# Chunked-attention scores on TensorE: contracting over 64 partitions of one half of the array instead of 128 with zeros

## The chip, the cores and the metric

The kernel runs on all 8 NeuronCores of one Trainium2 chip, two sequences per core, with no exchange between cores. The metric is the device time of the slowest core, in microseconds (us). Kernels are compared on the same chip.

## The reference

Two layers over a residual stream `h` of 2048 frames x 1024 features, 16 sequences. In each layer, with `x = RMSNorm(h)` and one combined projection `z = x @ w_in`, two mixers run side by side:

```python
# mixer A: 8 heads of 64; each 64-frame chunk attends to itself and the 8 chunks before it
s = einsum('bnqhd,bnkhd->bhnqk', qc, kb) * 64 ** -0.5
o_a = softmax(s + bias[rel], over valid keys) @ vb
# mixer B: multi-head latent attention, 4 heads, block-causal over all chunks before
o_b = mla_attention(c_q, c_kv, k_rope, ...)
h = h + concat(o_a * silu(gate_a), o_b * silu(gate_b)) @ w_out
h = h + (p[i] @ w_pe) * sigmoid(RMSNorm(h) @ w_pg + b_pg)
```

and a last RMSNorm after the second layer. The change is in the first line alone: the scores of mixer A, whose sum runs over the 64 features of a head.

## The kernel before, in words

A core works on 8 slices `n` of 512 frames per layer (4 of each sequence; `t` is a slice's place in its sequence). For each slice `S1` projects: it makes queries, keys, values and gates of both mixers from the normalised slice. `T` is the attention of the slice. After all 8 slices, `OP` and `PLE` apply the output projection and the embedding gate. Activations lie with features on the partitions and frames along the free dimension.

**Heads of mixer A.** Two heads share a tile of 128 partitions: tile `c` holds head `2c` in partitions 0 to 63 and head `2c+1` in 64 to 127. The keys `KA` are stored so, both heads in one 128-partition tile. The queries `QA` (view `qav[:, c, par, :]`) are stored once per head: for `par` 0 the lower 64 partitions hold the head's queries and the upper 64 hold zeros, for `par` 1 the other way round (L939, L940 fill the halves with queries). The zeros are written once per layer by `pads` (L1293, L1294), on GpSimd. A score matmul contracts over all 128 partitions, and the zeros take the other head out of the sum.

**Units of `T`.** A unit is one tile of scores: for A a head and one of 5 groups of key blocks (4 groups where `t` is 0), for B a head and a key block. `a_scores` issues one or two matmuls into one of two PSUM banks (512 columns in all; less in some groups where `t` is 0), `a_exp` an exponential on ScalarE and a multiplication by the bias on VectorE, `a_pv` the products with the values, each of 65 columns. B has two matmuls of up to 512 columns per score tile and products of 129 columns. Two units of A are followed by one of B until A has run out. The loop of `T` issues the scores two units ahead of the exponential.

**What sets the order.** Every operation is recorded by a helper and has the helper's line in the profile: L351 is a matmul (`mm`), L355 an f32 matmul (`mm4`), L359 a transpose (`tr`), L363 a ScalarE activation, L369, L382, L386 and L389 VectorE (or GpSimd) operations, L392 a memset, L396 a DMA. So rows are told apart by tile names: `sb_qa,sb_ka` are the scores of A, `sb_va,sb_pt` its products with the values, `sb_qb,sb_ckt` the scores of B, `sb_ckvt,sb_pt` the products of B, `sb_hb,sb_w` projections, `sb_pt` the exponentials. A list scheduler (`arrange`) puts all operations in order before the program is built, with one cost per operation, taken for a matmul from its columns alone; the attention `T` goes first, and projections of the next slice fill TensorE's gaps. On the chip each engine runs its list in that order and waits by semaphores.

Of the kernel before, what the change touches and what calls it, by code (L numbers as in the profile page):

```python
# [299 lines left out]
def fsize(ap):  # L300
    n = 1
    for s, c in list(ap.ap)[1:]:
        n *= c
    return n


def build_program(taps=()):
# [36 lines left out]
    def SB(name, shape, dt):  # L344
        cnt[0] += 1
        return top.enter_context(nc.sbuf_tensor(f"sb{cnt[0]}_{name}", shape, dt))

    def mm(out, lhsT, rhs, start, stop, reads, writes, last, skip=False):
        n = fsize(out)
        c = 0.003 + n / 2256 if n >= 256 else 0.03 + n * 0.00052  # L350
        S.op("pe", lambda h: h.matmul(out, lhsT=lhsT, rhs=rhs, start=start, stop=stop, skip_group_check=skip),  # L351
             reads=reads, writes=writes, inc=last, cost=c)
# [38 lines left out]
    def MEMSET(ap, val, reads, writes, eng="pool"):  # L391
        S.op(eng, lambda h: h.memset(ap, val), reads=reads, writes=writes, cost=0.15 + fsize(ap) * 0.0006)  # L392
# [12 lines left out]
    with top:  # L405
        PSA = top.enter_context(nc.psum_tensor("psa", [128, 8 * 512], F32))
        PS = [PSA[:, i * 512:(i + 1) * 512] for i in range(8)]
        PSB = [PSA[:, i * 512:(i + 1) * 512].bitcast(BF16) for i in range(8)]
        PR = [Region(f"ps{i}") for i in range(8)]
# [13 lines left out]
        KA = SB("ka", [128, 4096], BF16)  # L423
        ka_r = [Region(f"ka{i}") for i in range(2)]
        QA = SB("qa", [128, 4096], BF16)
        qa_r = Region("qa")
# [34 lines left out]
        par = SB("par", [128, 79], F32)  # L461
# [335 lines left out]
        qav = QA[:, :].rearrange("p (c k t) -> p c k t", c=4, k=2)  # L797
# [156 lines left out]
        def T(l, n):  # L954
# [9 lines left out]
            for i in range(3):  # L964
                tl = []
# [9 lines left out]
            def a_scores(hh, ti):  # L975
                bk = SB2.next()
                c, par = hh // 2, hh % 2
                tl = tiles[ti]
                for (j, q0, q1) in tl:
                    sl = cur if j >= 0 else prev  # L980
                    jj = j % 4
                    mm(PS[bk][:, q0 * 128:q1 * 128], KA[:, sl * 2048 + c * 512 + jj * 128:sl * 2048 + c * 512 + (jj + 1) * 128],
                       qav[:, c, par, q0 * 128:q1 * 128], True, True, [ka_r[sl], qa_r], [PR[bk]], (j, q0, q1) == tl[-1])
                return bk

            def a_exp(hh, ti, bk, pi):
# [99 lines left out]
            def scores(u):  # L1086
                return a_scores(u[1], u[2]) if u[0] == "a" else b_scores(u[1], u[2])
# [8 lines left out]
            for k in range(nu + 16):  # L1096
# [4 lines left out]
                kind, hh, j, lastu = units[k]  # L1101
# [183 lines left out]
        def pads(l):  # L1285
            S.at("Z")
            if l == 0:
                S.need("init")
            else:
                S.need(f"Q_{l - 1}_7")  # L1290
                S.join(hown_r[0], hx_r[0])
                S.join(hown_r[1], hx_r[1])
            MEMSET(qav[64:128, :, 0, :], 0.0, [], [qa_r])  # L1293
            MEMSET(qav[0:64, :, 1, :], 0.0, [], [qa_r])  # L1294
            for i in range(2):
                for hh in range(4):
                    h0 = 64 if hh % 2 == 0 else 0
                    MEMSET(QB[h0:h0 + 64, i * 4096 + 2048 + hh * 512:i * 4096 + 2048 + (hh + 1) * 512], 0.0, [], [qb_r[i]])
            for i in range(2):
                MEMSET(VA[:, i, :, :], 1.0, [], [va_r[i]])  # L1300
            if l == 0:
                MEMSET(CKV[:, :, 128:130], 1.0, [], ckv_r)
            S.flag(f"Z{l}")

        load_w1(0, ("x0",))
        prep_rope()
        prep_e(0, ("W0",))
        pads(0)
        for l in range(2):
            if l > 0:  # L1310
                load_w1(l, (f"W2_{l - 1}",))
                prep_e(l, (f"T_{l - 1}_7",))
                pads(l)
                S.at("P")
                S.need(f"OPs_{l - 1}_7")
            for n in range(NG):
                if l == 0:
                    x_norm(n)
                else:
                    x_load(l, n)  # L1320
                S1(l, n)
                T(l, n)
            phase2_loads(l)
            if l == 0:
                for n in range(0, NG, 2):
                    OP(l, n)
                    OP(l, n + 1)
                    PLE(l, n)
                    PLE(l, n + 1)
            else:  # L1330
                OP(l, 0)
                for n in range(1, NG):
                    OP(l, n)
                    PLE(l, n - 1)
                PLE(l, 7)
# [59 lines left out]
```

How the kernel before makes its waits and increments, by code:

```python
                def body(h, ops=ops):  # L277
                    for fn, waits, incd in ops:
                        for (k, v) in waits:
                            h.wait_ge(sems[k], v)
                        if fn is None:
                            continue
                        ins = fn(h)
                        if incd is not None:
                            ins.then_inc(sems[incd[0]], incd[1])
```

## Time and profile before

| what | value |
|---|---|
| time, median of 2 runs | 2323.75 us (2322.31 and 2325.19) |
| profiled execution, span of the slowest core | 2313.7 us (cores: 2304.7 to 2313.7) |
| TensorE matmuls busy | 2062.2 us, 89% of the span |
| ScalarE busy | 1275.5 us, 55% |
| VectorE busy | 1249.8 us, 54% |
| GpSimd busy | 177.3 us, 8% |
| mean granted TensorE clock | 0.974 to 0.978 |

The span runs from the first to the last instruction of a core; the page gives no other time for the profiled execution. The median of the runs is 10.05 us above that span. A matmul's row shows `128*128`, the size of the part of the array that the instruction uses, then the shape of its output. A matmul's busy time contains the time from its last column to its end, in which the next one already streams; so the sum of such rows is more than the engine's own time, and the step from start to start is what one matmul costs in a stream.

### The profile page before, as it was taken

To read this page: it belongs to the slowest core of one execution; us is meant where nothing else is said; L and a number is where in the kernel's file an instruction comes from. 1 tells how busy PE (TensorE), PEld (TensorE's weight loads), DVE (VectorE), ACT (ScalarE), POOL (GpSimd) and SP (SyncE) were. 2 spreads that over 40 slices of the span, in tenths; PEclk is the share of its full clock that TensorE was granted. 3 is DMA by queue.
4 is the path that set the end of the run, shared out by engine and by line. 5 is a ranking of instruction groups with operands and counts; after the bars stand their busy time and mean duration, and the time that the engine had idled before them with its cause. 6 is when DMAs were issued, how large, how long until landed. Compare 5 with 4: busy or idle time off the path is not lost.

```text
span 2313.7 us, 45897 instructions; the slowest of 8 cores (2304.7 to 2313.7 us)
## 1 busy us (share of the span) xinstructions
PE 2062.2 (89%) x14260; PEld 1019.9 (44%) x14532; DVE 1249.8 (54%) x2629; ACT 1275.5 (55%) x2333; POOL 177.3 (8%) x504
## 2 busy tenths in 40 slices
PE   4589899999889899999979888899988999999996
PEld 2134545454444445444434444445444444544443
DVE  4264645535463443665574564644466454367777
ACT  2254756665465667556533463747346375755554
POOL 4000000000000110000020000000001000000000
PEclk9799999998999999999999999999999999999998
DMA  8351312212122455655341120111112223544522
GB/s 170 101 161 48 95 65 72 69 47 74 42 74 56 76 111 154 194 152 165 114 155 45 48 63 30 55 39 41 35 55 63 49 67 95 146 110 141 160 87 78
DMA packets 108282, 208.42 MB, mean 90 GB/s; under 512 B 12188, under 2 KB 29328, under 8 KB 105488
## 3 DMA queue, kind: packets, MB, share of 16 engines
q1 hardware_dynamic: 99120, 177.68, 24.4%
q0 software_dynamic: 8928, 27.79, 7.3%
q8 instruction: 126, 2.06, 0.4%
q14 instruction: 108, 0.88, 0.1%
HBM read 181.18 MB, written 52.03 MB: 101 GB/s over the span
## 4 chain that ended last, share of the span: by engine, by line
PE 72%; DVE 8%; issue 7%; ACT 6%; DMA 4%; POOL 1%; SPq 0%; DVEq 0%; ACTq 0%; POOLq 0%
PE psa L351 70%; ACT sb_pt L363 4%; PE psa L359 2%; PE psa L355 1%; ACT sb_onb L363 1%; DVE sb_pt L382 1%; DVE sb_mx L382 1%; POOL sb_rwc L369 1%; DMA sb_hb<-w_out 1%; DMA ropes<-sb_ckt 1%; DVE sb_sc L369 1%; DVE sb_hb L382 1%; DVE sb_pt L369 1%; DVE sb_qb L369 1%; DMA sb_sc<-mixd 0%
## 5 line engine op out<-in xcount | busy, mean ns | idle before, releaser
L363 ACT ACTIVATE sb_pt<-psa 128x512 bf16<-128x512 f32 (+3 forms) x1248 | 653.9, 548 | 181.2 <-PE psa L351 145.3
L351 PE MATMUL psa<-sb_hb,sb_w 128*128 128x512 bf16 x2474 | 611.3, 384 | 34.6 <-DVE sb_sg L382 19.7
L351 PEld LDWEIGHTS psa<-sb_hb,sb_w 128*128 128x128 bf16 x2560 | 240.8, 98 | 293.4 <-issue 69.8
L351 PE MATMUL psa<-sb_qb,sb_ckt 128*128 128x512 bf16 (+3 forms) x1212 | 332.7, 347 | 15.9 <-ACT sb_pt L363 9.3
L351 PE MATMUL psa<-sb_ckvt,sb_pt 128*128 128x129 bf16 x2176 | 241.7, 221 | 5.7 <-POOL sb_pt L392 2.8
L369 DVE TENSOR_TENSOR sb_pt<-sb_pt,sb_eb 128x384 bf16<-128x384 bf16 (+2 forms) x608 | 172.4, 294 | 132.0 <-ACT sb_pt L363 125.8
L351 PE MATMUL psa<-sb_qa,sb_ka 128*128 128x256 bf16 (+3 forms) x866 | 213.8, 299 | 30.9 <-ACT sb_pt L363 22.5
L351 PEld LDWEIGHTS psa<-sb_ckvt,sb_pt 128*128 128x128 bf16 x2176 | 164.0, 98 | 88.8 <-issue 12.5
L351 PE MATMUL psa<-sb_w,sb_hb 128*128 128x512 bf16 x760 | 181.5, 384 | 13.4 <-DVE sb_sc L369 10.8
L351 PE MATMUL psa<-sb_va,sb_pt 128*128 128x65 bf16 x2240 | 158.2, 195 | 12.8 <-DVE sb_ona L369 3.4
L351 PEld LDWEIGHTS psa<-sb_va,sb_pt 128*128 128x128 bf16 x2240 | 118.2, 98 | 111.4 <-issue 90.9
L363 ACT ACTIVATE sb_sc<-psa 128x512 f32<-128x512 f32 x161 | 95.8, 596 | 112.7 <-PE psa L351 110.8
L389 DVE RECIPROCAL sb_rcp<-psa 128x2 f32<-128x2 f32 (+1 forms) x256 | 43.2, 173 | 185.8 <-PE psa L351 184.0
L363 ACT ACTIVATE sb_qa<-psa 64x512 bf16<-64x512 f32 x64 | 37.8, 591 | 177.6 <-PE psa L351 175.4
L382 DVE SCALAR_TENSOR_TENSOR sb_mx<-psa,sb_sg 128x512 bf16<-128x512 f32 (+1 forms) x128 | 88.2, 689 | 77.5 <-PE psa L351 72.2
L351 PEld LDWEIGHTS psa<-sb_qa,sb_ka 128*128 128x128 bf16 x896 | 74.4, 97 | 125.6 <-issue 108.0
L382 DVE SCALAR_TENSOR_TENSOR sb_sg<-sb_sc,psa 128x512 bf16<-128x512 f32 x128 | 87.8, 686 | 75.9 <-ACT sb_sc L363 67.3
L351 PEld LDWEIGHTS psa<-sb_qb,sb_ckt 128*128 128x128 bf16 x1280 | 92.6, 97 | 62.3 <-issue 44.8
L386 DVE CAST sb_ka<-psa 128x512 bf16<-128x512 f32 x64 | 44.3, 691 | 138.7 <-PE psa L351 131.8
L369 POOL TENSOR_TENSOR sb_rwc<-sb_rcs,sb_nhalf 128x4 f32<-128x4 f32 (+1 forms) x38 | 47.9, 1262 | 905.6 <-DVE sb_rcs L378 833.7
L363 ACT ACTIVATE sb_pt<-sb_pt,sb_par 128x512 f32<-128x512 f32 x128 | 92.2, 720 | 43.2 <-DVE sb_pt L369 36.3
L392 POOL MEMSET sb_pt<- 64x64 bf16 x352 | 51.4, 146 | 782.7 <-ACT sb_pt L363 424.4
(154 smaller groups left out, 2636.3 us busy)
## 6 DMA issues: line engine op xcount, KB each, us to landing
sb_xs<-x SPq DMA_DIRECT2D x112, 256.0 KB, 3.5
mixd<-sb_mx SPq DMA_DIRECT2D x128, 128.0 KB, 2.0
sb_xs<-h SPq DMA_DIRECT2D x56, 256.0 KB, 3.3
sb_w<-w_in POOLq DMA_DIRECT2D x24, 512.0 KB, 9.8
sb_rb<-rows SPq DMA_DIRECT2D x38, 256.0 KB, 3.6
sb_cs<-ropes SPq DMA_DIRECT2D x32, 256.0 KB
sb_w<-h SPq DMA_DIRECT2D x32, 256.0 KB, 5.4
y<-sb_w SPq DMA_DIRECT2D x32, 256.0 KB, 2.3
```

What stands on the lines that cost most here:

```text
L351: S.op("pe", lambda h: h.matmul(out, lhsT=lhsT, rhs=rhs, start=start, stop=stop, skip_group_check=skip), reads=reads, writes=writes, inc=l ...
L355: S.op("pe", lambda h: h.matmul(out, lhsT=lhsT, rhs=rhs, start=True, stop=True), reads=reads, writes=writes, inc=last, cost=0.31)
L359: S.op("pe", lambda h: h.transpose(out, in_, ident), reads=reads, writes=writes, inc=last, cost=0.097)
L363: S.op("act", lambda h: h.activation(out=out, in_=in_, func=func, **kw), reads=reads, writes=writes, cost=c)
L369: S.op(eng, lambda h: h.tensor_tensor(out=out, in0=in0, in1=in1, op=op), reads=reads, writes=writes, cost=dvec(fsize(out), half) if eng == ...
L382: S.op("dve", lambda h: h.scalar_tensor_tensor(out=out, in0=in0, scalar=scalar, in1=in1, op0=op0, op1=op1), reads=reads, writes=writes, co ...
L386: S.op(eng, lambda h: h.tensor_copy(out, in_), reads=reads, writes=writes, cost=dvec(fsize(out), half))
L389: S.op("dve", lambda h: h.reciprocal(out=out, in_=in_), reads=reads, writes=writes, cost=0.18)
L392: S.op(eng, lambda h: h.memset(ap, val), reads=reads, writes=writes, cost=0.15 + fsize(ap) * 0.0006)
```

## The change

The score matmuls of mixer A take only the 64 partitions of their head from `KA` and from the queries: partitions 0 to 63 for even heads, 64 to 127 for odd ones. The two memsets per layer that wrote the zeros are gone. Nothing else is touched: layout, buffers, banks and waits are the same.

```diff
                     sl = cur if j >= 0 else prev
                     jj = j % 4
-                    mm(PS[bk][:, q0 * 128:q1 * 128], KA[:, sl * 2048 + c * 512 + jj * 128:sl * 2048 + c * 512 + (jj + 1) * 128],
-                       qav[:, c, par, q0 * 128:q1 * 128], True, True, [ka_r[sl], qa_r], [PR[bk]], (j, q0, q1) == tl[-1])
+                    p0, p1 = par * 64, par * 64 + 64
+                    mm(PS[bk][:, q0 * 128:q1 * 128], KA[p0:p1, sl * 2048 + c * 512 + jj * 128:sl * 2048 + c * 512 + (jj + 1) * 128],
+                       qav[p0:p1, c, par, q0 * 128:q1 * 128], True, True, [ka_r[sl], qa_r], [PR[bk]], (j, q0, q1) == tl[-1])
                 return bk
```

```diff
-            MEMSET(qav[64:128, :, 0, :], 0.0, [], [qa_r])
-            MEMSET(qav[0:64, :, 1, :], 0.0, [], [qa_r])
             for i in range(2):
                 for hh in range(4):
```

In the built program of the change the 896 score matmuls of A carry the array part 64x128, at row 0 or at row 64; all other matmuls keep 128x128. The order of TensorE, VectorE, ScalarE and of the DMA queue of SP is the same before and after. A piece of TensorE's list in the attention of slice 3 of the first layer (the same in both kernels), where scores of A (`sb_qa,sb_ka`) stand between products and projections:

```order
L351 MATMUL psa<-sb_qa,sb_ka 128x384
L351 MATMUL psa<-sb_qa,sb_ka 128x128
L351 MATMUL psa<-sb_ckvt,sb_pt 128x129 x4
L351 MATMUL psa<-sb_qb,sb_ckt 128x512 x2
L351 MATMUL psa<-sb_va,sb_pt 128x65 x4
L351 MATMUL psa<-sb_qa,sb_ka 128x512
L351 MATMUL psa<-sb_va,sb_pt 128x65 x4
L351 MATMUL psa<-sb_hb,sb_w 128x512
L351 MATMUL psa<-sb_qa,sb_ka 128x512
L351 MATMUL psa<-sb_ckvt,sb_pt 128x129 x4
```

In this piece the list goes from scores of A to other matmuls and back three times. Over the whole list the 896 score matmuls stand in 603 unbroken stretches, each with other matmuls before and behind it. In 4 places two neighbouring score matmuls are of different halves.

GpSimd's list loses two rows, once at the start of each layer:

```order
 L369 TENSOR_TENSOR sb_rcs<-sb_rcs,sb_nhalf 128x4
 L396 DMA sb_w<-w_in 128x2048 x7
-L392 MEMSET sb_qa 64x4x512 x2
 L392 MEMSET sb_qb 64x512 x8
 L392 MEMSET sb_va 128x2080 x2
```

The memsets of `sb_qb` and `sb_va` that stood behind them move up.

## Rows read from the trace of the kernel before

**Rows 1.** All cores: span and mean granted clock.
```profile
core 0: 2313.7 us, clock 0.974
...
die 0 (median of its cores): 2312.4 us, clock 0.975
die 1 (median of its cores): 2307.0 us, clock 0.976
```

**Rows 2.** The page: the chain that ended last, shares of the span by engine.
```profile
PE 72%; DVE 8%; issue 7%; ACT 6%; DMA 4%; POOL 1%; SPq 0%; DVEq 0%; ACTq 0%; POOLq 0%
```

**Rows 3.** Windows: span, busy time (instructions) per engine, clock; the attention of both layers.
```profile
120.00:870.00 750.00, 677.94 (x5033) 348.79 (x5126) 383.63 (x930) 439.63 (x845) 53.74 (x200) 0.97 0.28 76
1200.00:1975.00 775.00, 691.63 (x4930) 350.29 (x5022) 407.00 (x953) 410.21 (x786) 51.84 (x191) 0.98 0.20 56
```

**Rows 4.** TensorE's groups by shape: count, busy us, mean ns, idle before, releaser.
```profile
L351 PE MATMUL psa<-sb_hb,sb_w 128*128 128x512 bf16 x2474 | 611.3, 384 | 34.6 <-DVE sb_sg L382 19.7 <-DVE sb_rcs L378 3.6 <-DVE sb_hb L382 2.7
...
L351 PE MATMUL psa<-sb_va,sb_pt 128*128 128x65 bf16 x2240 | 158.2, 195 | 12.8 <-DVE sb_ona L369 3.4 <-DVE sb_pt L369 3.1 <-POOL sb_pt L392 0.8
...
L351 PE MATMUL psa<-sb_qa,sb_ka 128*128 128x512 bf16 x194 | 74.4, 383 | 7.7 <-ACT sb_pt L363 5.9
```

**Rows 5.** The chain by time, first attention: its longest piece of TensorE.
```profile
194.99 10.80 PE psa L351 x49
```

**Rows 6.** TensorE's timeline: start, us, line, tiles, shape, count, idle before.
```profile
250.08 0.28 PE L351 MATMUL psa<-sb_va,sb_pt 128*128 128x65 bf16 x4
250.20 0.38 PE L351 MATMUL psa<-sb_qa,sb_ka 128*128 128x512 bf16 x1
250.42 0.28 PE L351 MATMUL psa<-sb_va,sb_pt 128*128 128x65 bf16 x4
```

**Rows 7.** TensorE's groups of weight loads by shape.
```profile
L351 PEld LDWEIGHTS psa<-sb_qa,sb_ka 128*128 128x128 bf16 x896 | 74.4, 97 | 125.6 <-issue 108.0
```

**Rows 8.** Timeline of a score matmul after a wait: its matmul row, its load row.
```profile
218.91 0.38 PE L351 MATMUL psa<-sb_qa,sb_ka 128*128 128x384 bf16 x2 [0.18 <-ACT sb_pt L363]
...
218.88 0.13 PEld L351 LDWEIGHTS psa<-sb_qa,sb_ka 128*128 128x128 bf16 x2 [0.65 <-issue]
```

**Rows 9.** Waits of TensorE, whole span: total us, times, longest.
```profile
PE psa L351 <- ACT sb_pt L363: 33.5, 97, 1.1
```

**Rows 10.** The score tile: until when its engine sat idle before it.
```profile
  ACT sb_pt L363: 22.5, 59
```

**Rows 11.** The page: the exponentials of both mixers.
```profile
L363 ACT ACTIVATE sb_pt<-psa 128x512 bf16<-128x512 f32 (+3 forms) x1248 | 653.9, 548 | 181.2 <-PE psa L351 145.3
```

**Rows 12.** The chain by line within the first, then the second attention window.
```profile
by line: PE psa L351 72.4%; issue 6.7%; ACT sb_pt L363 5.6%; PE psa L359 2.1%; POOL sb_rwc L369 1.5%; DMA sb_sc<-mixd 1.4%; DVE sb_mx L382 1.4%; DMA sb_hb<-w_out 0.9%; DVE sb_sc L369 0.9%; PE psa L355 0.8%; DMA sb_xs<-x 0.6%; DVE sb_pt L369
...
by line: PE psa L351 70.4%; issue 8.0%; ACT sb_pt L363 5.3%; DMA sb_hb<-w_out 2.0%; PE psa L359 1.8%; DVE sb_sc L369 1.6%; POOL sb_rwc L369 1.5%; DVE sb_mx L382 1.1%; DVE sb_hb L382 1.1%; DMA sb_sc<-rows 0.9%; DVE sb_qb L369 0.9%; PE psa L3
```

**Rows 13.** GpSimd's timeline: the memsets at the start of each layer.
```profile
27.07 3.72 POOL L392 MEMSET sb_qa<- 64x2048 bf16 x2
...
1194.14 3.72 POOL L392 MEMSET sb_qa<- 64x2048 bf16 x2
1197.97 4.98 POOL L392 MEMSET sb_qb<- 64x512 bf16 x8
```

**Rows 14.** ScalarE's timeline: the first write of the second layer into `sb_qb`.
```profile
1204.12 0.60 ACT L363 ACTIVATE sb_qb<-psa 128x512 bf16<-128x512 f32 x1 [4.84 <-PE psa L351]
```

**Rows 15.** GpSimd's timeline, first layer: the next operations after the memsets.
```profile
41.42 1.71 POOL L369 TENSOR_TENSOR sb_rcs<-sb_rcs,sb_nhalf 128x8 f32<-128x8 f32 x1 [0.74 <-DVE sb_rcs L378]
```

**Rows 16.** Windows: a stretch at the lower of the clock's levels.
```profile
60.00:80.00 20.00, 2.40 (x8) 0.78 (x8) 4.00 (x6) 0.60 (x1) 0.00 (x0) 0.50 0.44 107
```

## The prediction

> **What bounds the kernel now.** I read the cores first: all eight agree within half a percent, at a mean granted clock of 0.975 or close to it [rows 1], so one core stands for all. Then the chain that ended last: TensorE holds 72% of it, no other engine over 8% [rows 2]. Then the windows of the two stretches in which the score matmuls of mixer A stand, 120 to 870 and 1200 to 1975 us: 1525 us together, TensorE busy 677.94 + 691.63 = 1369.6 us (90%), ScalarE 850 us (56%), VectorE 791 us (52%) [rows 3]. Within these stretches the chain is again TensorE's: 72.4 + 2.1 + 0.8 = 75% in the first, 70.4 + 1.8 = 72% in the second, with the exponentials at 5 to 6% [rows 12]. The reader is to see that TensorE is not quite saturated, but that what is added to its stream in the attention mostly lengthens the kernel.
>
> **What a matmul costs there.** 49 matmuls of 512 columns in one piece of the chain took 10.80 us [rows 5], and one by itself has a row of 384 ns [rows 4]; so the step in a stream is (10.80 - 0.38) / 48 = 0.217 us, and 0.384 - 0.217 = 0.167 us is the tail between the last column and the end, in which the next matmul already streams. The rows of the place that the change touches show exactly this: products start at 250.08, the score matmul 0.12 later at 250.20, while the products' rows last until 250.36; the next products start at 250.42, 0.22 after the score matmul, though its row lasts until 250.58 [rows 6]. Both tails are hidden, at the way into the score matmul and at the way out. Four products of 65 columns take 0.12 us of the stream, so a unit of A is some 0.22 + 0.12 = 0.34 us of TensorE. Its exponential is 0.55 us on ScalarE [rows 11], but TensorE has B and the projections to do besides, and that is why it is the bound.
>
> **The change, part by part.**
>
> *The matmuls themselves: 0.* There are 896 before and after, with the same columns; a row's time goes by its columns (384 ns at 512 columns, 195 at 65 [rows 4]), and the columns stay. The weight loads stay 896 as well, 97 ns each beside the running matmul [rows 7]. No row shows a load or a matmul of 64 partitions; I bound a change of their own duration by nothing on both sides, since the number of columns sets all rows that there are.
>
> *Halves side by side: 0.* Two matmuls in different halves of the array could run at once. The order has 4 places where two such are neighbours; if each hid one of 0.217 us whole, the gain would be 0.9 us.
>
> *The way from one array part to the other: the term that decides.* In the kernel before every matmul row reads 128*128; nothing ever changes the part. Now the list has 603 stretches of score matmuls on a half between matmuls on the whole array, so 2 x 603 = 1206 changes. No row shows the price of one. From below it is nothing: a stream with new weights for every matmul has a step of 0.217 us, and the tail costs nothing in it. Below nothing I exclude, as the sum of columns does not fall. From above, the array must be empty before its part changes, and the new weights may only then go in: the tail of 0.167 us, plus the 0.03 us by which a load runs ahead of its matmul after a wait (218.88 to 218.91 [rows 8]), together 0.197 us. Between these lie two readings: the weights wait for the stream alone and a whole load of 0.097 us shows [rows 7], or the results wait too, 0.167 us. The nearest rows are these two, and I take the middle, 0.13 us per change, an estimate: 1206 x 0.13 = 157 us of TensorE's time.
>
> The Trainium skill, "TensorEngine Tiling (Array Packing)", section Tiling Modes, says that a change of the tiling mode drains TensorE; it names no time. No run here shows it yet. By that rule the tail of 0.167 us would be the price, 201 us in all; the same page's table of theoretical speedup promises up to 2x for contractions of at most 64, which would need the neighbours of different halves that this order does not have.
>
> *How much of it lies on the path.* The chain in the attention is TensorE's for about 0.75 of the time [rows 12]. TensorE waits for an exponential 97 times for 33.5 us in all [rows 9], and 59 of those, 22.5 us, stand before a score matmul [rows 10]: only there does a change fall into an existing wait, 59 of 603. The other idle time of the stretches, up to 1525 - 1370 = 155 us, can soak up some of the delay later on, where TensorE waits for something that is not delayed with it. 155 us is about as much as the whole added 157, but most of it follows TensorE's own work by way of ScalarE and would move with it. I take 0.75: 157 x 0.75 = 118 us. ScalarE and VectorE run at 56% and 52% and do not become the bound. A later score tile makes its exponential later, which makes the products two units on later; with two score banks the loop is already written for that, so I add nothing.
>
> *The memsets that go: 0.* Two per layer, 3.72 us a pair [rows 13]. In the first layer the next operation of GpSimd that others need starts at 41.42, after 0.74 us of idle time that VectorE ends [rows 15], so the memsets are covered. In the second the memsets of the second query buffer follow until 1202.95, and the first write into that buffer comes at 1204.12, released by TensorE [rows 13, 14]. If that cover failed, 2 x 3.7 = 7.4 us is the most that could be gained.
>
> **Sum.** The profiled span is 2313.7 us and the median of the runs is 10 us above it, which I take as a constant around the span. 2313.7 + 118 = 2432 us of span, so a time of 2323.75 + 118 = 2442 us, 5.1% more.
>
> **The rivals.**
>
> *A. The change of part costs nothing, or next to it.* This is the other side: not slower. The weights for the other part go in behind the running matmul, as all weights do now, and the streams follow at their columns' pace. For it speaks that every hand-over in the rows, whatever the tiles and shapes, hides tail and load; against it, that none of these rows changes the part, and that sums that pass through 128 rows cannot mix with sums that end after 64. The time would be 2324 us, or 2317 with the memsets' gain. It decides below 46.5 / (1206 x 0.75) = 0.051 us per change: from there on the result is within 2%.
>
> *B. The full price, nothing hidden but what stands in front of a wait.* 0.197 us per change, with a share of 0.85 on the path: 1206 x 0.197 x 0.85 = 202 us, time 2526 us. For it speaks the 90% of TensorE and the few waits at the changes [rows 3, 10]; against it, the 155 us of idle time.
>
> *C. A price is there, but the idle time takes it.* At 0.097 us the sum is 117 us, and if two thirds vanish in the 155 us of idle time, 39 us are left: 2363 us, within 2%. For it speaks that ScalarE's exponentials of 0.55 us pace the units of A by themselves [rows 11]; against it, that the chain names them for only 5 to 6% [rows 12].
>
> *D. The clock follows.* With gaps at every change TensorE is less busy, and the granted clock, 0.97 and 0.98 in the attention, could fall for stretches to the lower level, 0.50, as it did around 60 to 80 us where TensorE had 2.4 us of work in 20 [rows 3, 16]. The new gaps are short and between them work goes on, so I give it little; if a tenth of the 1525 us ran at the lower level, TensorE's 137 us of work there would double, and the time would go beyond 2550 us.
>
> *E. Faster.* It would need the granted clock to rise in the attention to 1.00, at most 0.025 x 1525 = 38 us, with a free change of part and the memsets' 7: 2279 us, just under 2%. Nothing in the rows promises both.
>
> *F. The change does not do what it says.* The built program has 64x128 on all 896, so the rows should; if they still read 128*128, A's time holds.
>
> **How the numbers follow.** My forecast, slower with a price around 0.1 to 0.17 us per change, has a chance of 0.53, B 0.13, D 0.03: slower by over 2% in all 0.69. A has 0.17, C 0.08, F 0.01, together 0.26 for no difference. E and whatever I do not see leave 0.05 for faster. About 2% is what a measurement of this kernel tells from no change. The predicted time is the forecast's, 2442 us. The range goes from 2320, which takes in A and C, to 2530, B's end; outside lie D, E and the part of A with the memsets' gain. The forecast alone would have 2390 to 2490.
>
> **What would show it.** In the trace after, the rows of the score matmuls should read 64*128, 896 of them with the same columns. In the timeline the step from a product group to a score matmul and from the score matmul to the next group should be longer than 0.12 and 0.22 us by the price of a change; by their difference the price is read directly. TensorE's busy time should rise or its idle time before `sb_qa`, `sb_va` and `sb_ckvt` rows should, and the two attention stretches should grow by some 60 us each while the stretches without attention stay. The prediction is wrong if these steps keep their length (A), if they grow and the stretches do not (C), if the granted clock in the attention leaves 0.97 (D), or if the growth of the stretches is far from 0.75 of 1206 times the price.

## The result, and the profile after

The changed kernel takes 2365.28 us (2362.11 to 2368.45) against 2323.75: a ratio of 1.0176, 95% interval [1.013, 1.0223]. In a second set of runs, with more rounds (e13 below), the ratio was 1.0193 [1.0178, 1.0209], 45 us. So it is slower, by a little less than 2%. I had forecast 118 us more; 42 to 45 came.

The page of the kernel after: the engines' busy time, then the chain that ended last, by engine.

```profile
PE 2164.3 (92%) x14532; PEld 1016.6 (43%) x14532; DVE 1251.4 (53%) x2629; ACT 1281.7 (54%) x2333; POOL 170.1 (7%) x500
...
PE 80%; DVE 7%; issue 5%; DMA 3%; ACT 3%; POOL 1%; SPq 0%; DVEq 0%; ACTq 0%; POOLq 0%
```

TensorE's share of the chain rose from 72% [rows 2] to 80%; the busy time of every other engine moved by less than 8 us. The record shown has all 14532 matmuls of the program, but the one of the kernel before is of core 0 and has 14260: 272 rows are missing, so its busy times are a little short, and a hole reads as a wait. Six of its eight cores have complete records. On these TensorE's share before is 75 to 77%, on the complete ones after 79 to 80%. The windows after, from the first to the last score matmul of each layer and between them (core 5, columns as in [rows 3]):

```profile
110.40:889.60 779.20, 726.46 (x5101) 345.97 (x5100) 382.83 (x925) 440.04 (x841) 53.51 (x199) 0.95 0.28 72
889.60:1266.50 376.90, 359.73 (x2195) 158.68 (x2192) 216.11 (x350) 207.98 (x343) 25.93 (x42) 0.97 0.48 145
1266.50:2024.60 758.10, 706.70 (x4917) 338.30 (x4916) 386.62 (x920) 408.57 (x778) 45.60 (x184) 0.98 0.18 54
```

The same stretches of the kernel before (core 0):

```profile
120.00:865.30 745.30, 674.65 (x5003) 346.90 (x5096) 381.63 (x925) 436.62 (x840) 53.60 (x199) 0.97 0.28 75
865.30:1240.00 374.70, 352.77 (x2156) 158.33 (x2199) 216.23 (x351) 208.57 (x344) 29.55 (x44) 0.99 0.49 148
1240.00:1977.40 737.40, 663.80 (x4826) 340.33 (x4917) 385.37 (x920) 404.98 (x778) 45.70 (x184) 0.99 0.19 55
```

The two attention stretches grew by 34 and 21 us on these cores, the stretch between them by 2. As the median of all eight cores, the two attention stretches together went from 1481 to 1530 us, +48 (+46 in the second set); the rest is the same within 2 us. So all that the change costs lies where the score matmuls stand.

TensorE's groups after, the score matmuls by shape (columns as in [rows 4]):

```profile
L351 PE MATMUL psa<-sb_qa,sb_ka 64*128 64x512 bf16 x224 | 88.8, 396 | 5.3 <-ACT sb_pt L363 4.9
...
L351 PE MATMUL psa<-sb_qa,sb_ka 64*128 64x128 bf16 x224 | 49.6, 222 | 6.8 <-ACT sb_pt L363 4.5
```

They read 64*128, and their own time is close to before (383 ns at 512 columns [rows 4]). What is new is seen in the steps. TensorE's timeline (core 5), then its weight loads:

```profile
211.61 0.38 PE L351 MATMUL psa<-sb_hb,sb_w 128*128 128x512 bf16 x1
211.93 0.39 PE L351 MATMUL psa<-sb_qa,sb_ka 64*128 64x512 bf16 x1
212.24 0.40 PE L351 MATMUL psa<-sb_ckvt,sb_pt 128*128 128x129 bf16 x4
...
211.92 0.09 PEld L351 LDWEIGHTS psa<-sb_qa,sb_ka 64*128 64x128 bf16 x1 [0.24 <-issue]
212.24 0.11 PEld L351 LDWEIGHTS psa<-sb_ckvt,sb_pt 128*128 128x128 bf16 x2 [0.23 <-issue]
```

A projection matmul of 512 columns starts at 211.61, and the score matmul 0.32 later, not 0.22; the products follow 0.31 after that, not 0.22. Nothing is waited for at either place. The loads explain it. In a stream of 512 columns a load starts 214 ns before its matmul, at the start of the stream ahead of it (median of the rows before). At a change it starts 91 to 102 ns after the last column (the start of the row ahead plus its columns at 2.4 GHz), and the matmul 4 ns behind the load's start. So the load itself does not get longer (92 to 96 ns); it is held back. Over all rows of all eight cores at the full clock, the median step from a product of 65 columns to a score matmul is 126 ns where it was 29 to 38, from a projection matmul to a score matmul 312 instead of 216 to 218, and from a score matmul of 512, 256 or 128 columns to the next matmul of the whole array 319, 202 and 148, where a stream needs 215, 109 and 55. So **a change of the array part costs 0.093 to 0.104 us**, with little regard to what stands before it; 1206 of them are some 112 us at 0.093. Of these 112 us only 42 to 48 arrived.

The waits of TensorE for exponentials after, the row that answers to [rows 9], and behind it the row of core 1 of the kernel before, whose record is complete:

```profile
PE psa L351 <- ACT sb_pt L363: 19.8, 46, 1.1
...
PE psa L351 <- ACT sb_pt L363: 25.6, 76, 1.1
```

The 97 waits of 33.5 us in [rows 9] are core 0's, with its holes. The complete records before have 73 to 76 waits of 25.6 to 27.3 us, so these rows lost some 6 us. And the chain by line in the first attention, the row that answers to the first of [rows 12], then that of core 1 before:

```profile
by line: PE psa L351 81.7%; issue 4.2%; PE psa L359 2.4%; ACT sb_pt L363 2.2%; POOL sb_rwc L369 1.5%; DVE sb_mx L382 1.3%; DMA sb_xs<-x 1.0%; DMA sb_sc<-rows 0.7%; PE psa L355 0.7%; DVE sb_sc L369 0.7%; DVE sb_qb L369 0.6%; DVE sb_rcp L389 
...
by line: PE psa L351 75.1%; issue 5.9%; ACT sb_pt L363 4.3%; PE psa L359 2.4%; POOL sb_rwc L369 1.5%; DVE sb_mx L382 1.4%; DMA sb_xs<-x 1.2%; PE psa L355 0.9%; DVE sb_sc L369 0.9%; DVE sb_hb L382 0.8%; DMA sb_sc<-rows 0.6%; DVE sb_pt L369 0
```

The exponentials' share fell from 5.6% (4.0 to 4.8% on the complete records) to 2.2% (2.1 to 2.7%). The delay was partly put into waits that were there. One place shows it without any sum: from a score matmul of B with 512 columns to a score matmul of A behind it, the median step was 513 ns before, 297 more than a stream needs. After, with a change of the part in it, it is 452.

### The profile page after: what moved, and what is told of

Read it like the earlier page. It is cut to its first block, busy times and chain, and to the rows that moved or that the text cites. A ratio compares the mean times of both kernels' runs of the same rounds, so it can differ in the third digit from the quotient of the medians.

```text
span 2360.6 us, 46169 instructions; the slowest of 8 cores (2347.8 to 2360.6 us)
## 1 busy us (share of the span) xinstructions
PE 2164.3 (92%) x14532; PEld 1016.6 (43%) x14532; DVE 1251.4 (53%) x2629; ACT 1281.7 (54%) x2333; POOL 170.1 (7%) x500
## 4 chain that ended last, share of the span: by engine, by line
PE 80%; DVE 7%; issue 5%; DMA 3%; ACT 3%; POOL 1%; SPq 0%; DVEq 0%; ACTq 0%; POOLq 0%
PE psa L351 77%; PE psa L359 2%; ACT sb_pt L363 2%; PE psa L355 1%; DVE sb_mx L382 1%; POOL sb_rwc L369 1%; DVE sb_pt L382 1%; ACT sb_onb L363 1%; DMA ropes<-sb_ckt 1%; DVE sb_sc L369 1%; DVE sb_hb L382 1%; DVE sb_qb L369 1%; DMA sb_sc<-rows 0%; SPq L396 0%; DMA sb_hb<-w_out 0%
## 5 line engine op out<-in xcount | busy, mean ns | idle before, releaser
L351 PE MATMUL psa<-sb_hb,sb_w 128*128 128x512 bf16 x2560 | 628.5, 384 | 25.8 <-DVE sb_sg L382 19.8
L351 PEld LDWEIGHTS psa<-sb_hb,sb_w 128*128 128x128 bf16 x2560 | 233.6, 98 | 314.1 <-issue 94.0
L351 PE MATMUL psa<-sb_qb,sb_ckt 128*128 128x512 bf16 (+3 forms) x1280 | 353.2, 353 | 6.5 <-ACT sb_pt L363 4.4
L351 PE MATMUL psa<-sb_qa,sb_ka 64*128 64x256 bf16 (+3 forms) x896 | 232.6, 309 | 19.5 <-ACT sb_pt L363 15.1
L351 PEld LDWEIGHTS psa<-sb_ckvt,sb_pt 128*128 128x128 bf16 x2176 | 152.9, 98 | 114.9 <-issue 55.3
L351 PEld LDWEIGHTS psa<-sb_va,sb_pt 128*128 128x128 bf16 x2240 | 123.8, 100 | 100.7 <-issue 70.5
L351 PEld LDWEIGHTS psa<-sb_qa,sb_ka 64*128 64x128 bf16 x896 | 65.9, 94 | 154.1 <-issue 134.6
L351 PEld LDWEIGHTS psa<-sb_qb,sb_ckt 128*128 128x128 bf16 x1280 | 98.0, 98 | 48.9 <-issue 28.0
L351 PEld LDWEIGHTS psa<-sb_w,sb_hb 128*128 128x128 bf16 x768 | 71.3, 99 | 93.7 <-issue 25.9
```

## The experiments

The first theory (slack): every change costs 0.093 us, and waits of the attention take back the larger part. Its first rival: a change costs only a third of that on average, all of it on the path. A third reading came up on the way, the granted clock.

**e3, the price in another stage.** In the output projection of the kernel before:

```diff
-                    mm(PS[bk], wo_ap(kc, fc), mxin(hb, kc), kc == 0, kc == 7, ...)
+                    rr = 64 if kc % 2 else 128
+                    mm(PS[bk], wo_ap(kc, fc)[0:rr], mxin(hb, kc)[0:rr], kc == 0, kc == 7, ...)
```

> The kernel before, attention untouched; in the output projection every second of the 8 matmuls of a sum contracts over the lower 64 partitions only (half of those products are left out of the sum). Same matmuls, same columns, 1024 changes of the array part in a stage where TensorE has few waits. Theory of slack: nearly the whole price shows, 1024 x 0.095 = 97 us times 0.8 to 1.0, so 78 to 97 us, ratio 1.034 to 1.042. Rival of the small price: 1024 x 0.034 = 35 us, ratio 1.015.

Measured: 1.0407 [1.0382, 1.0432], 95 us. That is 0.092 us per change, and all of it on the path. The small price falls. Two windows of e3, the one from the last score matmul of the first layer to the first of the second, and the one behind the last (core 1):

```profile
866.50:1291.60 425.10, 405.80 (x2191) 162.08 (x2192) 216.64 (x350) 208.53 (x343) 29.53 (x44) 0.98 0.43 131
...
2031.90:2414.40 382.50, 361.66 (x2033) 150.77 (x2030) 222.63 (x358) 197.12 (x322) 22.26 (x36) 0.98 0.33 104
```

They grew from 374.7 and 336.3 us by 50 and 46, each with some 510 changes; the attention kept its length. TensorE stands still in these two stretches too, 70 us before and 68 in e3 by the count of steps that is explained further down. So these waits took nothing back: idle time alone does not hide a delay.

**e4 and e12, a half without many changes.** In e4 all eight matmuls of a sum use `[0:64]`. In e12 two sums are built in turn, the base for e11.

> As e3, but all 8 matmuls of a sum contract over the lower 64 partitions (half of the sum is left out): 1024 matmuls on a half, and only 298 changes of the part. Theory of slack (the change of part costs, not the half itself): 298 x 0.095 = 28 us at most, 20 to 28 us, ratio 1.009 to 1.012, well under e3. Small price: 10 us, ratio 1.004. Rival, that a matmul on a half is itself slower: as much as e3 or twice as much, ratio 1.03 and more.

e4 has no comparison that stands: its runs spread from 2348 to 2399 us, and in the profiled one cores 1, 3 and 4 had a granted clock of 0.946 to 0.947. Its fastest run, 2348, is close to the 2350 of e12, in which the question was put again.

> As e11 in the same order, but both sums over the lower 64 partitions (half of each sum is left out). 1024 matmuls on one half, 292 changes of the part. If only the change of the part costs: 292 x 0.093 = 27 us at most, 18 to 27 us, ratio 1.008 to 1.012. If a matmul on a half is itself slower: more than that.

Measured: 1.0109 [1.0079, 1.0139], 25 us: 0.087 us for each of the 292 changes. A matmul on a half has the step of one on the whole array (216 ns at 512 columns in its rows). The half is free; the change is not. Of the 25 us up to 7 can be the clock's: in the two stretches of the projections the lower level lasted 48 us against 33 before.

**e11, two halves in turn.**

```diff
+                    for kc in range(8):
+                        for f in (fc, fc + 1):
+                            r0 = 64 * (f % 2)          # e12: r0 = 0
+                            mm(PS[pair[f]], wo_ap(kc, f)[r0:r0 + 64], mxin(hb, kc)[r0:r0 + 64], ...)
```

> The kernel before, attention untouched; in the output projection two sums are built at a time, matmul by matmul in turn, one over the lower 64 partitions and one over the upper 64, into two banks (the other half of each sum is left out). 835 neighbours of different halves, 292 changes of the array part. Theory that halves run side by side when they are neighbours: 1024 matmuls of 0.216 us take down to half, against e12 60 to 110 us less. Rival, they take turns: as e12, give or take 5 us. Rival, a change of half costs like a change of the part: 835 x 0.093 = 78 us more than e12.

Measured: 1.0032 [1.0015, 1.005], 18 us less than e12. The mechanism is there, the gain is not. TensorE's timeline of the output projection in e11 (core 3):

```profile
902.42 0.60 PE L351 MATMUL psa<-sb_sc,sb_hb 64*128 64x512 bf16 x4
903.82 0.61 PE L351 MATMUL psa<-sb_sc,sb_hb 64*128 64x512 bf16 x4
...
910.82 1.40 PE L351 MATMUL psa<-sb_sc,sb_hb 64*128 64x512 bf16 x6 [0.51 <-DVE sb_ka L369]
```

Four matmuls of 512 columns take 0.60 us, what two take on one half: neighbours of different halves start 3 or 4 ns apart, and a pair has a step of 216 ns, that of one matmul alone. The Trainium skill, "TensorE: Matmul & The Clock Gate", section Part 3: Packing small matmuls, has neighbouring row tiles start about 4 ns apart; these rows agree. The order of the change has 4 such neighbours.

TensorE's stream between and behind the attentions was 94 us shorter than in e12, but two things took most of it. TensorE now waits for VectorE and ScalarE, which add the residual and square, as in the last row: idle times of over 0.15 us before its rows make up 81 us of these stretches, 28 in e12. And the clock fell. The stretch behind the attentions, in e12 and then in e11:

```profile
1980.00:2330.00 350.00, 334.53 (x2071) 150.43 (x2069) 215.58 (x358) 196.38 (x328) 22.40 (x37) 0.97 0.43 112
...
1980.00:2330.00 350.00, 289.80 (x1984) 129.21 (x1984) 217.11 (x353) 189.55 (x315) 22.12 (x35) 0.91 0.34 111
```

The granted clock was 0.91 where it was 0.97.

**e2, half the dose.** Only even heads on their half: `p0, p1 = (0, 64) if par == 0 else (0, 128)`, with the memsets kept.

> Only even heads contract over their 64 partitions; odd heads keep 128 with zeros. 606 changes of the array part instead of 1206. Theory of slack (each change holds TensorE up by about 0.095 us, and short waits in the attention take back the larger part): at half the dose at most half the loss, 8 to 20 us, ratio 1.003 to 1.009. Rival of the small price (0.034 us per change, 41.5 / 1206, all of it on the path): 606 x 0.034 = 21 us, ratio 1.009. A rival by which odd heads, at rows 64 to 127, are the cost: ratio under 1.003.

Measured: 1.0083 [1.0061, 1.0104], 19 us for 606 changes, 0.032 each. It lies within both expectations and decides nothing between them; it excludes that the upper half alone is the cost. The clock is in it, too (below).

**e5 and e6, more dose.** The rotary scores of mixer B, padded with zeros in the same way, on their 64 partitions; in e5 alone, in e6 with the change.

```diff
-                mm(PS[bk][:, c0:SL], CKT[:, slot, 512 + jj * 128:512 + (jj + 1) * 128],
-                   QB[:, q + 2048 + hh * 512 + c0:q + 2048 + (hh + 1) * 512], False, True, ...)
+                h0 = (hh % 2) * 64
+                mm(PS[bk][:, c0:SL], CKT[h0:h0 + 64, slot, 512 + jj * 128:512 + (jj + 1) * 128],
+                   QB[h0:h0 + 64, q + 2048 + hh * 512 + c0:q + 2048 + (hh + 1) * 512], False, True, ...)
```

> The kernel before with another set of zero-padded matmuls put on their 64 partitions: the second matmul of each score tile of mixer B (the rotary part). Mixer A keeps its zeros. 1280 changes of the array part. Theory of slack (0.093 us per change in TensorE's stream, part of it taken back by waits of the attention): 119 us of stream, a share of 0.4 to 0.8 on the path, 48 to 95 us, ratio 1.021 to 1.041. Small price (0.034 us, all on the path): 44 us, ratio 1.019.

> Both sets on 64 partitions: the changed kernel plus e5. 2310 changes of the part, 215 us of TensorE's stream at 0.093 us. Theory of slack: the waits can be taken back only once, so the two together cost more than the sum of each alone (e5 + 41 us): 110 to 170 us, ratio 1.047 to 1.073. Additive rival (a fixed share of each change is on the path): e5 plus 0.018. Small price: 79 us, ratio 1.034.

Measured: e5 1.0256 [1.0226, 1.0286], 59 us; e6 1.0582 [1.0515, 1.0648], 135 us. The small price falls again. The two alone sum to 1.0256 + 0.0193 = 1.045, below e6's interval, and by the time the second set costs 135 - 45 = 90 us for 1104 changes, 0.082 each. But that is the slowest core's. The median core grew by 123 us in e6, by 61 in e5 and by 50 in the changed kernel (e13), so only some 11 us are over the sum, and the clock can hold about as much: its mean went from 0.975 to 0.961 in e6, to 0.972 in e5 and to 0.9685 in e13. The time does not exclude the additive rival; what speaks against it is the count of stalls below.

**e7 and e8, less to wait for.** Both kernels with exponentials over fewer columns (`x0, x1` the columns of the bias in A, the first half of a tile in B).

> The kernel before with shorter exponentials (from each layer's second slice on, they cover only the columns that get a bias, or half of a tile of B; the rest keeps old values), the order of all engines as before. It takes away most of TensorE's waits for ScalarE in the attention. By itself: some of the attention's 147 us of stalls of each layer go, ratio 0.96 to 0.99. It is the base for e8.

> The changed kernel with the shorter exponentials of e7 (the same columns left out). Theory of slack: with fewer waits to hide in, the difference to e7 grows from the change's 41 us towards the 112 us of its 1206 changes: 60 to 112 us. Small price, or a fixed share on the path: the difference stays at 41 us, give or take 10.

Measured: e7 0.9837 [0.9809, 0.9866], e8 1.0072 [1.0046, 1.0099]: a difference of 0.0235, 55 us (with both intervals, some 46 to 64). It is larger than the change's 45, as the theory has it, but below what I wrote for it, and the rival's upper end is 51. Not decided by the time of this pair.

**e9 and e10, more to wait for.** The exponentials in pieces of 64 columns, ScalarE's time in the attention 1225 us instead of 842.

> The kernel before with slower exponentials: each is done in pieces of 64 columns (the same result), the order of all engines as before. TensorE waits more for ScalarE in the attention. By itself: ratio 1.05 to 1.25. It is the base for e10.

> The changed kernel with the slower exponentials of e9. Theory of slack: the waits now have room for the 1206 changes, and the difference to e9 falls from 41 us to under 20 us. Small price, or a fixed share on the path: it stays at 41 us, give or take 10.

Measured: 1.1213 [1.1187, 1.1238] and 1.1348 [1.1322, 1.1373]: a difference of 0.0135, 31 us. It fell, but not under 20; my expectation missed. The cores' rows show what kept it up. First e9, then e10, medians of the dies with the mean granted clock:

```profile
die 0 (median of its cores): 2599.5 us, clock 0.967
die 1 (median of its cores): 2600.1 us, clock 0.967
```

```profile
die 0 (median of its cores): 2626.7 us, clock 0.951
die 1 (median of its cores): 2634.4 us, clock 0.947
```

The clock fell with the change. Time at the lower level (0.5) within the attention, median of the cores: 113 us in e9, 183 in e10. At half the clock TensorE loses up to half of that time, so up to 35 us can be the clock's: all of the 31. The same count for the others: before 48 us, after 78 and 78, e2 78, e5 68, e6 108, e7 46, e8 89; e3, whose attention is that of before, 48.

**e1, e13 and e14, the memsets.**

```diff
+            MEMSET(qav[64:128, :, 0, :], 0.0, [], [qa_r])
+            MEMSET(qav[0:64, :, 1, :], 0.0, [], [qa_r])
```

> The changed kernel with the four memsets of zeros put back (they write halves of the query buffer that nothing reads any more). Theory of cover: the memsets lie beside other work, so the ratio to the kernel before stays what the change has, 1.018, give or take 0.003. Rival: the memsets were worth up to 7.4 us of gain inside the measured loss, and the ratio rises to 1.021.

> The changed kernel once more, in more rounds. If the memsets are covered, its ratio and that of e14 agree within 0.002, both between 1.018 and 1.021, and the share of the 112 us on the path is 0.37 to 0.44. If the memsets' removal is a gain of its own, e13 stays at 1.0176 and e14 at 1.0215.

> The changed kernel with the memsets of zeros put back, beside e13 on the same chip. Covered memsets: within 0.002 of e13. Memsets worth their time: 0.003 (7.4 us) above e13.

Measured: e1 1.0215 [1.0189, 1.024], e13 1.0193 [1.0178, 1.0209], e14 1.0251 [1.0222, 1.0279]. By the ratio the memsets cost 13 us, more than the 7.4 us that they take. The traces do not have it where the memsets stand: the first score matmul comes at 115.3 us in e13 and 117.0 in e14 (115.3 in e1, 114.1 after), the stretch between the attentions lasts 375.0 and 374.9 (374.8 in e1; medians of the cores). In the profiled e14 cores 1 and 5 took 2375.2 and 2382.5 us, at a clock of 0.963 and 0.959. All other cores of e14 lie between 2352 and 2365 us. The time is that of the slowest core, and these two lost theirs in the attention, at a lower clock. The median over all cores of the runs compared is 2358.8 us in e13 and 2360.1 in e14, so the 13 us are the slowest cores' alone. Why these lost time, and whether the memsets have a part in it, stays open.

## Why the prediction was wrong

**Right: the place and the sign.** The rows read 64*128, the steps on the way in and out grew, the attention grew and nothing else did. Slower was the forecast's side; its size was not.

**The price: in the range, on the high side.** I took 0.13 us, the middle between a load that shows (0.097) and the tail (0.167). It is 0.093 to 0.104. That this is close to 0.097 is chance: no load shows, it is held back for about that long. By this term alone the sum would have been 112 x 0.75 = 84 us. The rule of the Trainium skill, "TensorEngine Tiling (Array Packing)", section Tiling Modes, that a change of the mode drains TensorE, holds in the sense that the new weights go in only when the stream has left; the whole tail is not paid. Rival A (free) is excluded by e3, B's 0.197 too.

**The share on the path: the step that failed.** I took 0.75 from TensorE's share of the chain. It is 45 / 112 = 0.40, and some of the 45 belongs to the clock. Three readings went wrong.

First, I called TensorE 90% busy and saw 155 us of idle time. I had worked out myself that a row's duration contains 0.167 us of tail in which the next matmul could stream, and then used the time that such rows cover as the engine's load. A wait shorter than the tail leaves no idle time in any row. Counted by steps (each row with its columns at 2.4 GHz and 2.5 ns, which gives the 216 and 56 ns of the rows), TensorE's stream in the attention is 1182 of 1489 us in e3, whose attention is that of the kernel before and whose records are complete: 79%, with 307 us of stalls, twice what I saw. In the trace after, the same count gives 1183 us of stream, 114 us of changes and 240 us of stalls: the stalls gave back about 66 us.

These stalls still contain what the lower level of the clock costs. With each row's columns at the clock granted to it, and 0.0945 us for each change (of the 0.093 to 0.104 above), what is left is TensorE standing still. Median of the cores with complete records, in us of the attention:

| run, and its base | changes there | their price | stalls of base and run | given back |
|---|---|---|---|---|
| e2, before | 604 | 57 | 277, 234 | 43 |
| the changed kernel, before | 1200 | 113 | 277, 198 | 80 |
| e5, before | 1100 | 104 | 277, 216 | 62 |
| e6, before | 2124 | 201 | 277, 160 | 117 |
| e8, e7 (less to wait for) | 1200 | 113 | 235, 170 | 65 |
| e10, e9 (more to wait for) | 1200 | 113 | 525, 406 | 119 |

So the waits gave back 80 of the 113 us. Nearly all of it stood in three places of the loop of scores, exponentials and products: before the scores of A (68 us before, 34 after), before the products of A (44, 19) and before the scores of B (40, 24). With less to wait for the changes got back less, with more to wait for all of their price, and e6 got back 117 of 201 us where e5 and the changed kernel together make 142 of 217. So a wait takes back a delay only once.

Second, I wrote that most of the idle time follows TensorE's own work and would move with it. In the projections it does (e3: 70 and 68 us). In the attention half of it did not: the 152 us of the three places became 77. The chain's share says which engine ended the waits in this execution; it doesn't say how much delay fits in before that happens. The doses say it better: per change, the time of the slowest core grew by 0.032 us at 606 (e2), 0.037 at 1206, 0.046 at the 1280 of e5, 0.082 for 1104 more in e6, and 0.092 in the projections (e3); the clock's part is in all of them.

Third, the rows that I read for the waits [rows 9, 10] and for the idle time [rows 3] are of the core with 272 missing rows. The complete records have 73 to 76 waits for exponentials and not 97, and 123 to 134 us of idle time in those windows, not 155. Even with the holes the 155 us were far less than the 277 us of stalls in the table.

**Rival C** (a price, and idle time that takes two thirds) came closest, by its mechanism and its 39 us of loss; I gave it 0.08, since I thought that ScalarE's small share of the chain spoke against it.

**Rival D**, the clock, I gave 0.03 in its large form. In a small form it is in the result: 48 us at the lower level in the attention became 78, which at half the clock is up to 15 us of TensorE's time. How the 45 us divide between the changes and the clock stays open; by this bound 30 to 45 are the changes themselves, and the table's 113 - 80 leaves 33.

**The memsets** were rightly set to nothing where they stand; the ratio of e14 is not explained.

The range took the result in because its lower end was that of A and C, not because the sum came near.

No kernel of these experiments beats the one before without leaving work out. Pairs of different halves would need two heads' scores as neighbours, which was not tried: by these numbers a single pair saves one matmul of 0.215 us at most and pays two changes, 0.19.

## What to carry to other kernels

A matmul on half of the array was not cheaper here than one over zeros on the whole array, and each way in and out of the half cost about 0.093 us of TensorE's stream: stay with the zeros, unless many matmuls on parts stand together or neighbours use different parts. Take TensorE's load from the steps between starts, not from the rows' durations: waits shorter than the tail are room for delay that no idle time shows. Count the rows of a record first, and read waits from a core whose record is complete. And a share of the chain is no exchange rate for added delay: where an engine waits for something that the delay does not move, the wait takes it back (the attention); where the wait follows the engine's own work, all of the delay counts (the projections).

## What the runs showed of the hardware

- The price of a change hardly depends on the direction or on the columns of the matmul before it (97 and 95 ns into the part behind 65 and behind 512 columns, 93 to 104 out of it), and lies below the tail of 167 ns. Behind the one-column matmuls of e12, whose own step is 25 ns, it is 71 (a step of 96). At the lower level of the clock it is larger: in the changed kernel (both sets) a step of 512 columns is 426 ns in a stream, 566 into the part and 537 out of it.
- At a change the load of the new weights starts 91 to 102 ns after the last column (kernel after); in a stream of 512 columns it starts with the stream ahead, 214 ns before its own matmul.
- Two matmuls of 512 columns on different halves of the array and into different banks take 216 ns together, as long as one (e11).
- TensorE was granted the lower level (0.50) for longer in the runs with more changes or more stalls, but not in step with their number: in the attention 48 us before, 78 after, and the same 78 in e2 with half of the changes; 68 in e5, 108 in e6, 183 in e10. What makes it fall was not tried. The longest fall in the kernel after, which core 5 alone has, windows before and in it:

```profile
741.50:751.80 10.30, 7.59 (x67) 3.84 (x67) 3.18 (x10) 6.31 (x12) 1.28 (x4) 1.00 0.54 94
751.80:775.70 23.90, 23.63 (x121) 10.39 (x121) 8.96 (x28) 11.23 (x21) 1.01 (x7) 0.50 0.11 21
```

In the 10.3 us before the fall TensorE's rows cover 7.59 us; at 0.50 they cover 23.63 of 23.90, with a step of 426 ns for 512 columns where it is 216 at the full clock.
